# Unread matrix products in TensorE's waits: a two-layer decoder with DeltaNet, RWKV-7 and retention on one core

## The chip, the core and the metric

The kernel runs on one core of a Trainium2 chip. The core has five engines that run programs of their own and meet at semaphores: TensorE (PE in the profile; its weight loads are the row PEld), VectorE (DVE), ScalarE (ACT), GpSimd (POOL) and SyncE (SP), which issues the transfers of weights. TensorE multiplies a stationary operand of up to 128 rows and columns with a moving one of up to 512 columns and writes to PSUM, which has eight banks of 128 partitions by 512 float32. All data here is float32. The metric is the device time of one execution in microseconds (us), as a median over runs.

## The reference

One inference step over 256 prompt tokens (one sequence) and 8 x 4 decode tokens, 288 in all. Each of the two layers does:

```
h = rmsnorm(x);  z = h @ w_in                      # columns of three head groups
DeltaNet  (6 heads x 64): conv, l2-norm, chunks of 64 tokens:
    u = u0 - kcd @ S;  o = q_dec @ S + qk @ u;  S = S * g_last + k_dec^T @ u
RWKV-7    (6 heads x 64): the same chunk form with a vector decay, v k^T added to S
retention (4 heads, 32 x 64): rotary q and k, masked q k^T v, state update
x += concat(o_dn, o_rw, o_rt) @ w_out
x += swiglu(rmsnorm(x))          # layer 0: dense; layer 1: top 2 of 8 experts
```

The prompt starts from zero states and has four chunks of 64 tokens; each decode sequence of 4 tokens starts from a given state. Outputs are the tokens' results and all new states.

## The kernel before

Each engine's program is written out by hand in the order in which it is to run, one layer after the other; nothing plans or reorders it. TensorE's program for one layer is the list of calls at the end of `block.tensor`: norm transposes, input projection, then the mixing stage: DeltaNet's tiles and triangular inverses, its four chunks with RWKV's preparation between them, DeltaNet's decode step (`sample_chunks(l, 0)`), RWKV's tiles and inverses, its four chunks and decode step (`sample_chunks(l, 1)`), retention, the output projection, and at last the dense block or the experts.

PSUM banks go round: `fill(pe, key)` gives the next of the eight banks and makes TensorE wait until its user eight fills earlier has freed it; the last product into a bank raises its `full` semaphore, another engine reads it and raises `free`. `freed(pe, key)` makes TensorE wait until the reader of an earlier fill is done, and `wait` waits for a signal of another engine. `mm` is one product; `tr` a transpose by way of the identity `ident`, which lies in the constants `C` like masks and tables.

One chunk c of a group (y is 0 for DeltaNet, 1 for RWKV) is `chunk_reads` and `chunk_outputs`. The first multiplies by the state S (banks `WS`), from which VectorE makes U (its signal is `U_ok`). The second multiplies queries by S (bank `OI`), then waits for U and makes the state update (bank `S`) and the output (bank `O`). VectorE adds the update to S and signals `S_ok`, for which the next chunk's reads wait. Each product there has 64 rows and 64 columns; heads alternate between two halves of the partitions. `chunk_inputs` makes a tile's W and U0; for RWKV it has an extra product XV, which VectorE copies to `AV` before U0 is made.

`sample_chunks` does the decode tokens: 48 products with 8 columns each read the states (bank `SU`); ScalarE copies the result to `USO` and signals `USO_ok`; three transposes (bank `SUT`) turn it; VectorE subtracts and signals `U_ok`; the products into bank `O` follow. The tile of decode tokens has 32 rows.

`retention` rotates q and k with two products (banks `rot`); VectorE makes the rotated values (`rot_ok`); the transposes of three tiles follow (banks `rtn`), scores (`rtp`), RWKV's decode states, group means and variances, retention's outputs (`rto`, `rtc`), its prompt state (`rts`) and its decode state (`rtss`), which waits per head for GpSimd's spread values (`rtX_ok`). Then `out_projection` goes ahead with its first products.

Of the kernel before, what the change touches and what calls it, by code (L numbers as in the profile page):

```python
# [177 lines left out]
def trunk(nc, x_in, consts, route_consts, pcol, rw_w2a2, rw_g2, rw_w0, ln_final, router, w_in, w_out, ffn, moe,  # L178
          conv_state, shift_state, dn_state, rw_state, rt_state,
          y_out, conv_out, shift_out, p_dn, p_rw, p_rt, s_dn, s_rw, s_rt):  # L180
    with ExitStack() as ctx:
# [13 lines left out]
        def wait(eng, signal, layer, unit):  # L195
            eng.wait_ge(signal.sem, signal.at(layer, unit))
# [57 lines left out]
        C = sb("C", CN)  # L254
# [16 lines left out]
        U0 = above_ring(H, HD)  # L271
# [4 lines left out]
        S = sb("S", 2, 3, HD)  # L276
# [77 lines left out]
        ident = cst("ident")  # L354
# [127 lines left out]
        def fill(pe, *key):  # L482

            b, turn = len(fills) % 8, len(fills) // 8
            assert key not in fills, key
            fills[key] = (b, turn)
            if turn:
                pe.wait_ge(bank_free[b], turn)
            return banks[b], bank_full[b]
# [7 lines left out]
        def freed(eng, *key):  # L497

            b, turn = fills[key]
            eng.wait_ge(bank_free[b], turn + 1)  # L500

        def mm(pe, out, lhsT, rhs, start=True, stop=True):
            return nc.tensor.matmul(out, lhsT, rhs, start=start, stop=stop, skip_group_check=True)  # L503

        def tr(pe, out, in_):
            n = in_.shape[0]
            return nc.tensor.transpose(out, in_, ident[0:n, 0:n])  # L507
# [5 lines left out]
        def halves(t):  # L513

            if t == 2:
                return [slice(0, 32)]
            return [slice(0, 64), slice(64, 128)]
# [72 lines left out]
        def _(pe):  # L590
# [183 lines left out]
            def chunk_inputs(l, y, t):  # L774

                w = width(t)
                TT = inverse_memory(t)[0]
                freed(pe, l, y, "XT", t, LEVELS[t] - 1)
                if y:
                    wait(pe, natb_ok, l, t)  # L780
                    for k in range(2):
                        for odd in range(2):
                            freed(pe, l, 1, "products", t, k, odd)
                    b, full = fill(pe, l, "XV", t)
                    for x, h, odd, p in heads():
                        for r in halves(t):
                            i = mm(pe, b[r, h * HD:(h + 1) * HD], products(1, t, 1, x, 1)[r, :], nat[t][r, 2, h, :])
                    i.then_inc(full, 1)
                else:
                    for name in ("dnk", "dnv"):  # L790
                        freed(pe, l, name, t)
                rows = halves(t)[1:] if t == 0 else halves(t)
                parts = [fill(pe, l, y, "W", 2 * t + (len(halves(t)) - len(rows)) + k) for k in range(len(rows))]
                for x, h, odd, p in heads():
                    s = half(h)[0]
                    for r, (b, full) in zip(rows, parts):
                        i = mm(pe, b[s, p * w:(p + 1) * w], nat[t][r, 0, h, :], TT[r, x, :])
                        if x == H - 1:
                            i.then_inc(full, 1)
                if y:  # L800
                    freed(pe, l, "XV", t)
                v = AV if y else nat[t][:, 2, :, :]
                b, full = fill(pe, l, y, "U0", t)
                for x, h, odd, p in heads():
                    for r in halves(t):
                        i = mm(pe, b[r, h * HD:(h + 1) * HD], TT[r, x, :], v[r, h, :])
                i.then_inc(full, 1)

            def chunk_reads(l, y, c):

                t, cc = c // 2, c % 2
                rows = slice(64 * cc, 64 * cc + 64)
                cols = slice(CHUNK * c, CHUNK * (c + 1))
                st = S[:, y, :, :]
                if c:
                    freed(pe, l, y, "W", c)
                    wait(pe, S_ok, l, y * 4 + c - 1)
                    pair = [fill(pe, l, y, "WS", c, odd) for odd in range(2)]
                    for x, h, odd, p in heads():
                        s = half(h)[0]  # L820
                        b, full = pair[odd]
                        i = mm(pe, b[rows, p * HD:(p + 1) * HD], Q[s, p, 3, cols], st[s, p, :])
                        if p == 2:
                            i.then_inc(full, 1)

            def chunk_outputs(l, y, c):

                t, cc = c // 2, c % 2
                rows = slice(64 * cc, 64 * cc + 64)
                cols = slice(CHUNK * c, CHUNK * (c + 1))  # L830
                st = S[:, y, :, :]
                if c:
                    b, full = fill(pe, l, y, "OI", c)
                    for x, h, odd, p in heads():
                        s = half(h)[0]
                        i = mm(pe, b[s, p * CHUNK:(p + 1) * CHUNK], st[s, p, :], Q[s, p, 0 if y else 2, cols])
                    i.then_inc(full, 1)
                if c % 2 == 0:
                    freed(pe, l, y, "U0", t)
                if c:  # L840
                    wait(pe, U_ok, l, y * 4 + c - 1)
                b, full = fill(pe, l, y, "S", c)
                for x, h, odd, p in heads():
                    out = b[half(h)[0], p * HD:(p + 1) * HD]
                    if y:
                        mm(pe, out, nat[t][rows, 3, h, :], nat[t][rows, 2, h, :], stop=False)
                    i = mm(pe, out, nat[t][rows, 1, h, :], U[t][rows, h, :], start=not y)
                i.then_inc(full, 1)
                b, full = fill(pe, l, y, "O", c)
                for x, h, odd, p in heads():  # L850
                    out = b[half(h)[0], p * CHUNK:(p + 1) * CHUNK]
                    if y:
                        mm(pe, out, nat[t][rows, 2, h, :], products(1, t, 1, x, 0)[rows, :], stop=False)
                    i = mm(pe, out, U[t][rows, h, :], products(y, t, 0, x, 0)[rows, :], start=not y)
                i.then_inc(full, 1)

            def sample_chunks(l, y):
                freed(pe, l, y, "W", 4)
                wait(pe, ss_in, l, y)
                b, full = fill(pe, l, y, "SU")  # L860
                for q in range(NB):
                    cols = slice(SEQ + DS * q, SEQ + DS * (q + 1))
                    for x, h, odd, p in heads():
                        s = half(h)[0]
                        both = Q[s, p, 0:4:3, cols] if y else Q[s, p, 2:4, cols]
                        out = b[s, p * 64:(p + 1) * 64].rearrange("p (a b) -> p a b", a=2)[:, :, DS * q:DS * (q + 1)]
                        i = mm(pe, out, SS[s, p, q, :], both)
                i.then_inc(full, 1)
                wait(pe, USO_ok, l, y)
                b, full = fill(pe, l, y, "SUT")  # L870
                for p in range(3):
                    i = tr(pe, b[0:32, p * P:(p + 1) * P], USO[:, p, 1, :])
                i.then_inc(full, 1)
                wait(pe, U_ok, l, y * 4 + 3)
                b, full = fill(pe, l, y, "O", 4)
                for x, h, odd, p in heads():
                    out = b[half(h)[0], p * 32:(p + 1) * 32]
                    if y:
                        mm(pe, out, nat[2][0:32, 2, h, :], products(1, 2, 1, x, 0)[0:32, :], stop=False)
                    i = mm(pe, out, U[2][0:32, h, :], products(y, 2, 0, x, 0)[0:32, :], start=not y)  # L880
                i.then_inc(full, 1)
# [14 lines left out]
            def retention(l):  # L896
                wait(pe, z_ok, l, 29)
                for k in range(2):
                    b, full = fill(pe, l, "rot", k)
                    mm(pe, b[:, 0:NT], cst("rot"), rtz[:, k, :]).then_inc(full, 1)  # L900
                wait(pe, rot_ok, l, 0)
                for t, (t0, n) in enumerate(TILES):
                    b, full = fill(pe, l, "rtn", t)
                    for k, src in enumerate([aT[:, 2, t0:t0 + n], rtz[:, 2, t0:t0 + n], rtz[:, 3, t0:t0 + n]]):
                        i = tr(pe, b[0:n, k * P:(k + 1) * P], src)
                    i.then_inc(full, 1)
# [46 lines left out]
                i.then_inc(full, 1)  # L953
                b, full = fill(pe, l, "rtss")
                for h in range(RT_H):
                    wait(pe, rtX_ok, l, h)
                    i = mm(pe, b[32 * h:32 * h + 32, :], Kn(2, h)[0:32, :], UX[0:32, h, :, :].rearrange("p a b -> p (a b)"))
                i.then_inc(full, 1)
# [1574 lines left out]
```

## Time and profile before

| | us |
|---|---|
| median of three runs | 2061.61 |
| lowest, highest | 2058.06, 2064.24 |
| the profiled execution | 2065.16 |
| its span, first to last instruction | 2063.6 |
| TensorE busy | 1922.0 (93%) |
| VectorE busy | 441.4 (21%) |
| ScalarE busy | 263.9 (13%) |
| GpSimd busy | 98.9 (5%) |
| TensorE on the chain that ended last | 89% |
| VectorE on that chain | 6% |

The mean granted TensorE clock of the execution is 0.921 of full speed. Matmuls are pipelined and their ends are modelled, so a busy TensorE isn't TensorE at its peak: the granted clock has to be read beside it. A float32 product of this kernel shows as two records. A row of the timeline merges like instructions that follow each other; its length goes from the first start to the last end, and the bracket behind it says how long the engine was idle before and what released it. In the chain of waits each piece is what the next one waited for.

### The profile page before, as it was taken

How to read it: one execution, taken by the hardware profiler on the slowest of the kernel's cores; microseconds unless marked ns; L12 is line 12 of the kernel's file. 1: busy time of each engine (PE TensorE's matmuls, PEld its weight loads, DVE VectorE, ACT ScalarE, POOL GpSimd, SP SyncE). 2: the span in 40 equal slices, each digit the busy share in tenths (PEclk: the TensorE clock that was granted, in tenths of full speed). 3: DMA queues.
4: the chain of work that ended last, by engine and by line, in shares of the span. 5: the costliest groups of instructions: out<-in, count | busy, mean ns of one | idle time of the engine just before them, and what ended most of it. 6: DMA issues, size and time to landing. Idle time of an engine off the chain costs nothing.

```text
span 2063.6 us, 38906 instructions
## 1 busy us (share of the span) xinstructions
PE 1922.0 (93%) x17956; PEld 1055.4 (51%) x17956; DVE 441.4 (21%) x951; ACT 263.9 (13%) x600; POOL 98.9 (5%) x121
## 2 busy tenths in 40 slices
PE   7998787999999899887797999999999999999994
PEld 5768575566666577766556233333333333333331
DVE  2235454310000313456433100000000000000012
ACT  1142311110000112431121000100000000000010
POOL 0000003000000000001210000000000000000000
PEclk9998785899999999787686999999999999999997
DMA  6320002152232233000127999999999999999981
GB/s 222 116 65 3 1 35 79 62 214 123 122 123 92 92 113 98 2 3 35 32 74 288 364 382 394 408 394 405 391 410 401 406 395 411 390 412 401 402 373 55
DMA packets 64666, 453.40 MB, mean 220 GB/s; under 512 B 6160, under 2 KB 35152, under 8 KB 40048
## 3 DMA queue, kind: packets, MB, share of 16 engines
q1 hardware_dynamic: 58624, 431.17, 52.6%
q0 software_dynamic: 5456, 19.50, 2.6%
q8 instruction: 144, 2.36, 0.5%
q14 instruction: 26, 0.21, 0.0%
q10 hardware_dynamic: 416, 0.16, 0.0%
HBM read 440.82 MB, written 9.99 MB: 218 GB/s over the span
## 4 chain that ended last, share of the span: by engine, by line
PE 89%; DVE 6%; DMA 1%; issue 1%; POOL 1%; ACT 1%; DVEq 0%; SPq 0%; POOLq 0%; ACTq 0%
PE bank L503 86%; DVE ring L1245 2%; PE bank L507 2%; PE bank L1124 1%; POOL ring L511 1%; DVE work L1245 1%; DMA work<-hn_rows,slot_token 1%; DVE work L1248 0%; DVE hT L1245 0%; DMA ring<-ffn_dram 0%; DMA work<-y_rows,token_row 0%; DMA X<-x_in_dram 0%; ACT work L1949 0%; DVE X L1245 0%; DVE X L1915 0%
## 5 line engine op out<-in xcount | busy, mean ns | idle before, releaser
L503 PE MATMUL bank<-ring,hT 128*32 128x384 f32 (+3 forms) x6528 | 686.2, 534 | 0.9 <-DVE hT L1245 0.7
L503 PEld LDWEIGHTS bank<-ring,hT 128*32 128x32 f32 (+1 forms) x6528 | 255.7, 114 | 424.4 <-issue 402.6
L503 PE MATMUL bank<-hT,ring 128*128 128x288 f32 (+1 forms) x1664 | 420.5, 415 | 2.9 <-DMA ring<-ffn_dram 2.1
L503 PE MATMUL bank<-ring,work 128*32 128x512 f32 (+4 forms) x3168 | 391.4, 570 | 0.0
L503 PEld LDWEIGHTS bank<-hT,ring 128*128 128x128 f32 (+1 forms) x1664 | 319.7, 193 | 107.0 <-issue 15.2
L1245 DVE TENSOR_TENSOR work<-work,bank 128x384 f32<-128x384 f32 (+2 forms) x142 | 79.7, 561 | 809.0 <-ACT work L2158 550.6
L503 PEld LDWEIGHTS bank<-ring,work 128*32 128x32 f32 (+3 forms) x3168 | 130.3, 116 | 238.0 <-issue 234.9
L503 PE MATMUL bank<-ring 64*64 64x64 f32 (+10 forms) x1152 | 85.2, 311 | 18.2 <-POOLq L2359 10.3
L1932 ACT ACTIVATE ring<-bank 128x32 f32<-128x32 f32 (+7 forms) x142 | 42.3, 332 | 347.4 <-PE bank L503 272.0
L2158 ACT ACTIVATE work<-bank 128x512 f32<-128x512 f32 (+1 forms) x48 | 26.1, 544 | 419.7 <-PE bank L503 419.7
L503 PEld LDWEIGHTS bank<-ring 64*64 64x64 f32 (+6 forms) x1152 | 58.4, 161 | 38.7 <-POOLq L2359 15.5
L511 POOL TENSOR_TENSOR ring<-ring,C 32x512 f32<-32x512 f32 x36 | 44.0, 1244 | 375.8 <-DVE ring L1245 336.9
L1932 ACT ACTIVATE work<-bank 128x384 f32<-128x384 f32 (+2 forms) x62 | 29.9, 523 | 235.7 <-PE bank L1124 216.5
L507 PE MATMUL bank<-C,work 128*128 128x128 f32 (+3 forms) x214 | 33.9, 311 | 27.4 <-ACT work L1949 19.2
L503 PE MATMUL bank<-work 64*64 64x64 f32 x1728 | 55.2, 220 | 0.0
L1824 DVE COPY hT<-bank 128x512 f32<-128x512 f32 x8 | 5.5, 692 | 230.8 <-PE bank L503 230.8
L507 PE MATMUL bank<-C,ring 128*128 128x128 f32 (+1 forms) x84 | 21.2, 413 | 35.7 <-DVEq L1526 22.8
L503 PEld LDWEIGHTS bank<-work 64*64 64x64 f32 x1728 | 52.6, 136 | 1.0
L503 PE MATMUL bank<-work,ring 64*64 64x64 f32 (+1 forms) x1120 | 49.0, 243 | 0.0
L2394 POOL DMA_DIRECT2D y_rows<-hT x8 | 4.5, 556 | 869.1 <-DVE hT L1828 869.1
L1245 DVE TENSOR_TENSOR ring<-ring 128x384 f32<-128x384 f32 (+5 forms) x42 | 32.0, 774 | 65.0 <-ACTq L1974 54.7
L507 PEld LDWEIGHTS bank<-C,work 128*128 128x128 f32 (+3 forms) x214 | 27.2, 168 | 33.4 <-issue 14.3
(230 smaller groups left out, 1041.7 us busy)
## 6 DMA issues: line engine op xcount, KB each, us to landing
ring<-moe_dram SPq DMA_DIRECT2D x168, 2048.0 KB, 10.8
ring<-ffn_dram SPq DMA_DIRECT2D x22, 1536.0 KB, 12.8
ring<-w_in_dram SPq DMA_DIRECT2D x16, 1536.0 KB, 6.9
ring<-w_out_dram SPq DMA_DIRECT2D x4, 1536.0 KB, 6.8
ring<-w_in_dram SPq DMA_DIRECT2D x2, 1152.0 KB, 5.4
ring<-w_in_dram SPq DMA_DIRECT2D x2, 1072.0 KB, 5.3
ring<-w_out_dram SPq DMA_DIRECT2D x2, 1024.0 KB, 5.0
C<-consts_dram SPq DMA_DIRECT2D x1, 1912.5 KB, 14.4
```

The source lines that it names most:

```text
L503: return nc.tensor.matmul(out, lhsT, rhs, start=start, stop=stop, skip_group_check=True)
L507: return nc.tensor.transpose(out, in_, ident[0:n, 0:n])
L511: return eng.tensor_tensor(out, over(src, NB, 1), over(cst("bmask", rows=32), HD, 2), MUL)
L1124: i = nc.tensor.transpose(banks[bank][:, c * P:(c + 1) * P], hid_e[:, g, c * P:(c + 1) * P], ident)
L1245: return V.tensor_tensor(out, a, b, op)
L1824: V.tensor_copy(y_exp[:, 512:], banks[Y_BANKS[1]][:, :]).then_inc(y_ready, 1)
L1932: return A(out, in_, ACT.Copy)
L2158: A(hid_e[:, g, 0:n], banks[g][:, 0:n], ACT.Silu).then_inc(up_silu, 1)
L2394: pool.dma_start(to[at:at + CAP, 0:512], y_exp[0:CAP, 0:512]).then_inc(y_saved, 16)
```

## The change

A helper `keep_busy` issues one or more products of a square of the identity with columns of the constants, into a bank that `fill` has just given. Nobody reads the result: the real products into the same bank start anew and overwrite it. It is called at seven places, behind the bank's `fill`, which moves ahead of the wait for another engine where it stood behind it:

- `chunk_inputs` for RWKV: 256 columns ahead of the wait for XV's reader (the bank of U0);
- `chunk_reads`, chunks 1 to 3 of both groups: 256 columns ahead of the waits for W's reader and S;
- `chunk_outputs`, chunks 1 to 3 of both groups: 256 columns ahead of the wait for U;
- `sample_chunks`, both groups: two of 256 columns ahead of the wait for `USO_ok`, two ahead of the wait for U;
- `retention`: four of 512 columns ahead of the wait for `rot_ok`, with the first tile's bank;
- `retention`, decode state: three of 512 columns ahead of the first head's wait.

The identity's square is 64 x 64 in the chunks (32 x 32 for the decode tile's inputs), 32 x 32 in the decode steps and ahead of the decode state, 64 x 64 ahead of `rot_ok`.

```diff
--- before.py
+++ after.py
@@ -502,6 +502,11 @@
         def mm(pe, out, lhsT, rhs, start=True, stop=True):
             return nc.tensor.matmul(out, lhsT, rhs, start=start, stop=stop, skip_group_check=True)
 
+        def keep_busy(pe, bank, src, to, n, times=1):
+
+            for _ in range(times):
+                mm(pe, bank[to, 0:n], ident[src, src], C[src, 0:n])
+
         def tr(pe, out, in_):
             n = in_.shape[0]
             return nc.tensor.transpose(out, in_, ident[0:n, 0:n])
@@ -797,10 +802,11 @@
                         i = mm(pe, b[s, p * w:(p + 1) * w], nat[t][r, 0, h, :], TT[r, x, :])
                         if x == H - 1:
                             i.then_inc(full, 1)
+                b, full = fill(pe, l, y, "U0", t)
                 if y:
+                    keep_busy(pe, b, halves(t)[0], halves(t)[0], 256)
                     freed(pe, l, "XV", t)
                 v = AV if y else nat[t][:, 2, :, :]
-                b, full = fill(pe, l, y, "U0", t)
                 for x, h, odd, p in heads():
                     for r in halves(t):
                         i = mm(pe, b[r, h * HD:(h + 1) * HD], TT[r, x, :], v[r, h, :])
@@ -813,9 +819,10 @@
                 cols = slice(CHUNK * c, CHUNK * (c + 1))
                 st = S[:, y, :, :]
                 if c:
+                    pair = [fill(pe, l, y, "WS", c, odd) for odd in range(2)]
+                    keep_busy(pe, pair[0][0], slice(0, 64), rows, 256)
                     freed(pe, l, y, "W", c)
                     wait(pe, S_ok, l, y * 4 + c - 1)
-                    pair = [fill(pe, l, y, "WS", c, odd) for odd in range(2)]
                     for x, h, odd, p in heads():
                         s = half(h)[0]
                         b, full = pair[odd]
@@ -837,9 +844,10 @@
                     i.then_inc(full, 1)
                 if c % 2 == 0:
                     freed(pe, l, y, "U0", t)
+                b, full = fill(pe, l, y, "S", c)
                 if c:
+                    keep_busy(pe, b, rows, slice(0, 64), 256)
                     wait(pe, U_ok, l, y * 4 + c - 1)
-                b, full = fill(pe, l, y, "S", c)
                 for x, h, odd, p in heads():
                     out = b[half(h)[0], p * HD:(p + 1) * HD]
                     if y:
@@ -866,13 +874,15 @@
                         out = b[s, p * 64:(p + 1) * 64].rearrange("p (a b) -> p a b", a=2)[:, :, DS * q:DS * (q + 1)]
                         i = mm(pe, out, SS[s, p, q, :], both)
                 i.then_inc(full, 1)
+                b, full = fill(pe, l, y, "SUT")
+                keep_busy(pe, b, slice(0, 32), slice(0, 32), 256, 2)
                 wait(pe, USO_ok, l, y)
-                b, full = fill(pe, l, y, "SUT")
                 for p in range(3):
                     i = tr(pe, b[0:32, p * P:(p + 1) * P], USO[:, p, 1, :])
                 i.then_inc(full, 1)
+                b, full = fill(pe, l, y, "O", 4)
+                keep_busy(pe, b, slice(0, 32), slice(0, 32), 256, 2)
                 wait(pe, U_ok, l, y * 4 + 3)
-                b, full = fill(pe, l, y, "O", 4)
                 for x, h, odd, p in heads():
                     out = b[half(h)[0], p * 32:(p + 1) * 32]
                     if y:
@@ -898,9 +908,11 @@
                 for k in range(2):
                     b, full = fill(pe, l, "rot", k)
                     mm(pe, b[:, 0:NT], cst("rot"), rtz[:, k, :]).then_inc(full, 1)
-                wait(pe, rot_ok, l, 0)
                 for t, (t0, n) in enumerate(TILES):
                     b, full = fill(pe, l, "rtn", t)
+                    if t == 0:
+                        keep_busy(pe, b, slice(0, 64), slice(0, 64), 512, 4)
+                        wait(pe, rot_ok, l, 0)
                     for k, src in enumerate([aT[:, 2, t0:t0 + n], rtz[:, 2, t0:t0 + n], rtz[:, 3, t0:t0 + n]]):
                         i = tr(pe, b[0:n, k * P:(k + 1) * P], src)
                     i.then_inc(full, 1)
@@ -953,6 +965,7 @@
                 i.then_inc(full, 1)
                 b, full = fill(pe, l, "rtss")
                 for h in range(RT_H):
+                    keep_busy(pe, b, slice(0, 32), slice(0, 32), 512, 0 if h else 3)
                     wait(pe, rtX_ok, l, h)
                     i = mm(pe, b[32 * h:32 * h + 32, :], Kn(2, h)[0:32, :], UX[0:32, h, :, :].rearrange("p a b -> p (a b)"))
                 i.then_inc(full, 1)
```

## Rows read from the trace of the kernel before

**Rows 1.** The page, part 2: granted clock in 40 slices, tenths of full speed
```profile
PEclk9998785899999999787686999999999999999997
```

**Rows 2.** Stages: stretch, length, TensorE busy (records), granted clock, DMA share, GB/s
```profile
280.00:300.00 20.00, 19.69 (x636) 1.00 0.02 4
...
300.00:320.00 20.00, 18.57 (x420) 0.70 0.01 2
...
320.00:340.00 20.00, 12.79 (x141) 0.53 0.25 79
```

**Rows 3.** The same columns around three falls of the clock, 2 us each
```profile
216.00:218.00 2.00, 0.61 (x22) 1.00 0.00 0
...
218.00:220.00 2.00, 1.80 (x39) 0.81 0.00 0
...
306.00:308.00 2.00, 2.00 (x55) 1.00 0.04 8
...
308.00:310.00 2.00, 2.00 (x24) 0.50 0.00 0
...
340.00:342.00 2.00, 2.00 (x12) 1.00 0.00 0
...
342.00:344.00 2.00, 2.00 (x8) 0.53 0.00 0
```

**Rows 4.** Timeline: start, length, engine, line, tiles, shape, records [idle before <- releaser]
```profile
347.27 3.68 PE L503 MATMUL bank<-ring 32*64 32x512 f32 x8 [2.69 <-POOLq L2359]
...
350.88 3.25 PE L503 MATMUL bank<-hT,C 128*128 128x288 f32 x6
...
356.88 1.72 PE L503 MATMUL bank<-work,C 128*128 128x288 f32 x6 [0.27 <-DVE work L1245]
...
370.54 6.96 PE L503 MATMUL bank<-ring,hT 128*128 128x384 f32 x12
...
378.30 4.03 PE L503 MATMUL bank<-ring,hT 128*128 128x384 f32 x12
```

**Rows 5.** The chain that ended last: start, length, what; DeltaNet chunks 1 and 2
```profile
215.97 1.39 DVE ring L1494 x3
...
222.91 4.73 PE bank L503 x30
```

**Rows 6.** Timeline of DeltaNet chunks 1 and 2: TensorE's wait, VectorE's pair
```profile
218.20 2.98 PE L503 MATMUL bank<-ring 64*64 64x64 f32 x48 [1.59 <-DVEq L1434]
...
219.96 2.14 DVE L1245 TENSOR_TENSOR ring<-ring 128x864 f32<-128x864 f32 x2
```

**Rows 7.** Timeline of the decode steps: reads, transposes, read products
```profile
240.77 3.33 PE L503 MATMUL bank<-ring,SS 64*64 64x8 f32 x93
...
244.51 0.82 PE L507 MATMUL bank<-C,ring 128*32 128x128 f32 x3 [0.42 <-ACT ring L1932]
...
245.97 0.85 PE L503 MATMUL bank<-Rs_dn,ring 32*64 32x32 f32 x12 [0.63 <-DVE ring L1245]
...
318.81 5.31 PE L503 MATMUL bank<-ring,SS 64*64 64x8 f32 x93
```

**Rows 8.** Timeline of the RWKV chunks: chunk inputs, chunks 0 to 3
```profile
299.70 0.92 PE L503 MATMUL bank<-AV,work 64*64 64x64 f32 x24 [0.31 <-DVE AV L1541]
...
302.72 1.61 PE L503 MATMUL bank<-ring 64*64 64x64 f32 x48
...
305.53 3.19 PE L503 MATMUL bank<-ring 64*64 64x64 f32 x72 [0.49 <-DVEq L1434]
...
310.07 0.79 PE L503 MATMUL bank<-S,ring 64*64 64x64 f32 x9
...
314.27 0.36 PE L503 MATMUL bank<-S,ring 64*64 64x64 f32 x1
```

**Rows 9.** Timeline of retention: rotated transposes, prompt and decode state products
```profile
335.30 2.18 PE L507 MATMUL bank<-C,ring 128*128 128x128 f32 x9 [5.57 <-DVEq L1555]
...
368.07 2.54 PE L503 MATMUL bank<-ring 128*32 128x64 f32 x24
```

## The prediction

> **What bounds the kernel now.** I read the page first, then the stages, then the chain of waits and the timeline of the stretches that the change touches. The page's row of granted clock [rows 1] has two dips, one per layer: the chunk chains, the decode step and retention. TensorE is on the chain there most of the time, so it loses by the lower level and by waits that VectorE ends.
>
> When does the clock fall? Rows 3 show three falls. In 216 to 218 TensorE worked 0.61 of 2.00 us and the clock is down before 220. In 306 to 308 it worked all of 2.00 us on 64-row products, after an idle 0.49 us [rows 8], and has half the clock from 308 on. In 340 to 342 it worked all of 2.00 us, on 32-row retention products, and lost it as well. So being busy alone doesn't hold it; what TensorE is busy with counts.
>
> **What the change adds.** Per layer 23 unread products of 256 columns and 7 of 512: 3 in the RWKV chunk inputs, 12 in the six chunks with a predecessor (two each), 8 in the two decode steps, 4 ahead of the rotated transposes and 3 ahead of retention's decode state. A bank wait moves ahead of another wait at each place; the bank was last used eight fills earlier and the next real product needed it anyway, so I price that at nothing, and if a bank came late it would be late before, too. TensorE keeps its order, so an unread product delays all behind it by what the wait in front of it doesn't cover.
>
> Price of one: the trace counts two records per product. Twelve 384-column records take 4.03 us at full clock, so a 256-column product is 4.03/6 x 256/384 = 0.45; six 288-column records take 1.72 at full and 3.25 at half clock, 0.51 and 0.96 for 256 columns with the last one's tail [rows 4]. I take 0.44 and 0.88 (twice that for 512 columns: 0.88 and 1.76); the tail versions are the upper ends.
>
> Now place by place, in one layer; the second repeats it.
> 1. DeltaNet chunk 1: two products, 0.88 at full clock. VectorE is busy on token-shift work to 217.36 [rows 5] and TensorE then idles 1.59 us [rows 6]. Cost 0.
> 2. DeltaNet chunk 2: again two. VectorE's pair of multiplications runs 219.96 to 222.10 [rows 6] and its subtraction for this chunk follows only then, so at full clock both are hidden. If the clock holds, the next piece of the chain, 30 records in 4.73 us at half clock [rows 5], becomes 24 small ones (half of 48 in 1.61, 0.8 [rows 8]) and six of 288 columns (1.72 [rows 4]): 2.5. Gain 2.2, and VectorE's key products start that much sooner.
> 3. DeltaNet chunk 3: the state is long ready, nothing covers the first product: +0.44. The second lies under VectorE's subtraction.
> 4. Decode step, DeltaNet: 2 products at half clock are 1.76 against 0.42 us of idle, 2 more 1.76 against 0.63 [rows 7]. Idle counts from a modelled end, so a product starts some 0.15 to 0.2 us sooner: +1.2 and +0.9. Behind them wait the transposes, the read product, and VectorE's next keys: all on the chain. At full clock 0.46 + 0.25 = 0.7; with tails at half clock 2.8.
> 5. RWKV chunks: in the chunk inputs 0.44 against 0.31 us of idle [rows 8], 0 to 0.13 each; I take 0. Chunk 1 +0.44 for its first product; the second lies in the 0.49 us [rows 8]. Chunks 2 and 3 last 4.20 us each at half clock (310.07 to 314.27); the same chunk at full clock lasts 2.81 (302.72 to 305.53) [rows 8]. If the clock holds: 2.81 + 0.44 instead of 4.20, a gain of 0.95 each. The decode read behind them then takes 3.33 instead of 5.31 [rows 7], 2.0 less. Together -3.5. If it doesn't: +0.88 each for the first product, some 0.5 for the second, 0.6 in the short tile's chunk inputs, +0.44 in chunk 1: +3.8.
> 6. Decode step, RWKV: as 4, +2.1.
> 7. Ahead of the rotated transposes: 4 x 1.76 = 7.0 at half clock against 5.57 us of idle [rows 9]; with the tail +1.2. At full clock 3.5, hidden.
> 8. Ahead of retention's decode state: 3 x 1.76 = 5.3 at half clock, and no idle at all: the state products stand in one row with those ahead of them, 24 records in 2.54 us, and the output projection follows at 370.54 [rows 4, 9]. Full cost; at full clock 2.6.
>
> Does the clock hold? In 2 and 5 I lean to yes. The falls there followed idle stretches between groups of 64-row products, while the inverses' 64-row products, in pairs on both halves of the partitions, held 1.00 through 280 to 300 [rows 2]; unread products in the gaps bring the one closer to the other. In 4, 6 and 8 I say no: those products are 32 rows high, and 340 to 344 shows the clock lost in the middle of such work without a gap [rows 3]. Those of 7 are 64 rows high, but meet half the clock, and the RWKV chunks, nearly without gaps, didn't bring it back after 308: the 0.70 of 300 to 320 is 8 us at full clock and 12 at half [rows 2, 3].
>
> **A rule that differs.** The Trainium skill, TensorE: Matmul & The Clock Gate, section Why this matters for your kernels, says that the clock drops mid-kernel when long idle gaps lie between bursts, and wants none. By that rule filled gaps would hold it wherever they are filled. The trace disagrees at 308 and 342, where no long gap came before. By the rule the sum is that of the second rival below.
>
> **Sum.** Per layer 0 - 2.2 + 0.44 + 2.1 - 3.5 + 2.1 + 1.2 + 5.3 = +5.4; two layers +10.9. The profiled execution took 2065.2 us (its span and 1.6 around it) and would take 2076; it lies 3.6 above the median of 2061.6, from which I forecast **2072 us**. Own range 2066 to 2080.
>
> **Rivals.**
> - *The clock doesn't hold anywhere.* The unread products then only add: 0 + 0.44 + 2.1 + 3.8 + 2.1 + 1.2 + 5.3 = 14.9 per layer, and 1.4 in the first layer's place 2, where the clock is already down: +31, **2093**. For it: 64-row S and output products alone didn't hold it at 308. Against: the idle before them is filled.
> - *It holds wherever a wait is filled* (faster). Then places 4 and 6 cost 0.7 each, 7 nothing, 8 2.6, and what follows speeds up: the first output products 6.96 to 4.03 (-2.9), the group means 3.25 to 1.72 (-1.5), the state products 3.68 to half (-1.8) [rows 4]: 0 - 2.2 + 0.44 + 0.7 - 3.5 + 0.7 + 2.6 - 6.2 = -7.5 per layer, **2047**. It decides from the point where 32-row products keep the clock. Against: 342.
> - *The chunks hold it and it lasts into retention* (no change): the stretch of full clock that place 5 saves reaches the second decode step and a later one place 8, so that 6 costs 0.7, 7 nothing and 8 2.6: +0.2 per layer, **2062**. For it: falls come late after their cause. Against: the decode read's 8-column products end the full clock by themselves in the DeltaNet decode step.
>
> **How the numbers follow.** Forecast 0.42, clock nowhere held 0.20, held everywhere 0.18, lasting into retention 0.20. About 0.3% (6.2 us) is what a measurement can tell from no change: below 2055.4 is faster, above 2067.8 slower. Slower: 0.35 of the forecast's 0.42 and the first rival's 0.20, 0.55. Faster: 0.17 of the second rival and 0.05 of the third, 0.22. Within: 0.07 + 0.01 + 0.15 = 0.23. The range 2052 to 2094 takes in the first and third rival and leaves out most of the second.
>
> **What would show it.** Right: granted clock near 1.00 from the second RWKV chunk to the decode read, chunks of some 3.2 us, DeltaNet bonus products at full clock; still half the clock from the first decode transposes on, the idle of 0.42, 0.63 and 5.57 gone with unread products reaching past their ends, and some 5 us of them between retention's prompt state and its decode state. Wrong: half the clock in chunks 2 and 3 as now (2093), or full clock in the transposes, retention and the first output products (2047). A changed time in the dense block or the experts would mean that something else moved.

## The result, and the profile after

The changed kernel takes 2075.96 us, the median of four runs (2071.43 to 2077.05); beside it the kernel before took 2062.3 (four runs, 2058.06 to 2064.24). The ratio is 1.0065, with a 95% interval of 1.0043 to 1.0087: slower, by some 13.7 us. The profiled execution of the changed kernel is the shortest of its four, 2071.43 us.

The page after: span, engines, and the granted clock in 40 slices, which answers to [rows 1].

```profile
span 2069.9 us, 39120 instructions
PE 1950.4 (94%) x18076; PEld 1051.4 (51%) x18076; DVE 437.4 (21%) x951; ACT 263.8 (13%) x600; POOL 97.8 (5%) x121
PEclk9998886999999899887687999999999999999997
```

The two dips are still there. TensorE is busy 28 us more (1950.4 for 1922.0) and the span is only 6.3 longer (2069.9 for 2063.6): 22 us of its idle time are gone. The mean granted clock went from 0.921 to 0.927.

Stages and 2 us windows after, TensorE (stretch, length, busy and records, granted clock, DMA share, GB/s); they answer to [rows 2, 3].

```profile
216.00:218.00 2.00, 1.47 (x29) 1.00 0.00 0
218.00:220.00 2.00, 1.56 (x41) 1.00 0.00 0
...
300.00:320.00 20.00, 19.34 (x461) 0.93 0.01 3
...
308.00:310.00 2.00, 2.00 (x40) 1.00 0.00 0
...
320.00:340.00 20.00, 19.44 (x86) 0.56 0.26 79
```

In the DeltaNet chunks (216 to 220) the clock now holds where it stood at 0.81, and in the RWKV chunks it holds over 308, so that 300 to 320 has 0.93 for 0.70. From 320 to 340, the decode step and the start of retention, TensorE is busy 19.44 of 20 us where it was busy 12.79, and still has 0.56: full of work at the lower level.

The timeline after (start, length, engine, line, tiles, shape, records, idle before), the first layer, then three rows of the second. Line 503 is a product, 512 a transpose; `bank<-C` with 256 or 512 columns is an unread product, and the row of four products with `hT,C` stands behind the first output products.

```profile
238.07 2.94 PE L503 MATMUL bank<-ring,SS 64*64 64x8 f32 x93
240.94 1.05 PE L503 MATMUL bank<-C 32*32 32x256 f32 x4
...
242.46 1.91 PE L503 MATMUL bank<-C 32*32 32x256 f32 x4
244.30 0.85 PE L503 MATMUL bank<-Rs_dn,ring 32*64 32x32 f32 x12
...
298.38 0.92 PE L503 MATMUL bank<-AV,work 64*64 64x64 f32 x24
...
315.29 3.63 PE L503 MATMUL bank<-ring,SS 64*64 64x8 f32 x93
318.85 1.91 PE L503 MATMUL bank<-C 32*32 32x256 f32 x4
320.69 0.82 PE L512 MATMUL bank<-C,ring 128*32 128x128 f32 x3
321.44 1.91 PE L503 MATMUL bank<-C 32*32 32x256 f32 x4
...
326.94 7.09 PE L503 MATMUL bank<-C 64*64 64x512 f32 x8
333.95 2.18 PE L512 MATMUL bank<-C,ring 128*128 128x128 f32 x9
...
364.45 0.45 PE L503 MATMUL bank<-ring 128*32 128x64 f32 x16
364.83 4.28 PE L503 MATMUL bank<-C 32*32 32x512 f32 x5
...
371.61 5.95 PE L503 MATMUL bank<-ring,hT 128*128 128x384 f32 x12
377.40 1.13 PE L503 MATMUL bank<-hT,C 128*128 128x288 f32 x4
...
1050.24 0.68 PE L503 MATMUL bank<-ring 128*32 128x64 f32 x16
...
1057.81 5.89 PE L503 MATMUL bank<-ring,hT 128*128 128x384 f32 x12
1063.54 1.13 PE L503 MATMUL bank<-hT,C 128*128 128x288 f32 x4
```

The idle brackets of [rows 7] (0.42, 0.63) and [rows 9] (5.57) are gone; the unread products run past the end of each, and the next real work stands right behind them.

The chain of waits after (start, length, what): VectorE's token-shift piece ahead of DeltaNet chunk 1 (L1507; L1494 before) and chunk 2's 30 records, each in both layers, and VectorE behind the first decode step.

```profile
216.21 1.39 DVE ring L1507 x3
...
223.09 2.58 PE bank L503 x30
...
245.51 4.46 DVE ring L1258 x6
...
895.71 1.39 DVE ring L1507 x3
...
902.60 4.74 PE bank L503 x30
```

VectorE's same pieces in the chain of before, first layer and second (the token-shift piece of the first layer is in [rows 5]):

```profile
247.18 5.31 DVE ring L1245 x6
...
899.75 1.39 DVE ring L1494 x3
```

The row behind the first output products, in the timeline of before, both layers:

```profile
377.33 1.13 PE L503 MATMUL bank<-hT,C 128*128 128x288 f32 x4
...
1056.82 1.13 PE L503 MATMUL bank<-hT,C 128*128 128x288 f32 x4
```

**Where the time went.** Five stretches, from rows of both traces, first layer:

- DeltaNet chunk 2, the 30 records: 4.73 before [rows 5], 2.58 after: -2.15. In the second layer they take 4.74: nothing gained.
- DeltaNet decode step, from the end of the state reads to the end of the read product: 244.10 to 246.82 before [rows 7], 241.01 to 245.15 after, 2.72 to 4.14: +1.42. The first pair of unread products still ran at full clock there (1.05 us, the second pair 1.91). In the second layer, with both pairs at half clock, it is +2.48.
- RWKV, from the U0 products [rows 8] to the end of the decode read: 299.70 to 318.81 + 5.31 [rows 7], 24.42 before; 298.38 to 315.29 + 3.63, 20.54 after: -3.88. Second layer 24.39 to 20.87, -3.52.
- From there to the end of the rotated transposes: 324.12 to 335.30 + 2.18 [rows 9], 13.36 before; 318.92 to 333.95 + 2.18, 17.21 after: +3.85. Second layer +3.86. With the four 64-row products ahead of the transposes TensorE was busy 8.00 of 8.00 us from 326 to 334, and the granted clock stayed at 0.50.
- Retention's state products to the output projection: 368.07 to 370.54 [rows 4, 9], 2.47 before; 364.45 to 371.61, 7.16 after: +4.69. Of that 1.01 comes back in the first output products (6.96 [rows 4] to 5.95). In the second layer the same is 1048.13 to 1050.26 before, 1050.24 to 1057.81 after: +5.44, with 0.83 back.

These five are not the whole of a layer. From the token-shift piece to the row behind the first output products the first layer takes 161.36 us before (215.97 [rows 5] to 377.33) and 161.19 after (216.21 to 377.40): no change. The second takes 157.07 before (899.75 to 1056.82) and 167.83 after (895.71 to 1063.54): +10.8. In between, 4.1 us are gained (522.42 before, 518.31 after).

### The profile page after: what moved, and what is told of

Read it like the earlier page. It is cut to its first block, busy times and chain, and to the rows that moved or that the text cites. A ratio compares the mean times of both kernels' runs of the same rounds, so it can differ in the third digit from the quotient of the medians.

```text
span 2069.9 us, 39120 instructions
## 1 busy us (share of the span) xinstructions
PE 1950.4 (94%) x18076; PEld 1051.4 (51%) x18076; DVE 437.4 (21%) x951; ACT 263.8 (13%) x600; POOL 97.8 (5%) x121
## 4 chain that ended last, share of the span: by engine, by line
PE 90%; DVE 5%; DMA 1%; POOL 1%; issue 1%; ACT 1%; DVEq 0%; SPq 0%; POOLq 0%; ACTq 0%
PE bank L503 87%; PE bank L512 2%; DVE ring L1258 2%; PE bank L1137 1%; POOL ring L516 1%; DVE work L1258 1%; DMA work<-hn_rows,slot_token 1%; DVE work L1261 0%; DVE hT L1258 0%; DMA ring<-ffn_dram 0%; DMA work<-y_rows,token_row 0%; DMA X<-x_in_dram 0%; ACT work L1962 0%; DVE U L1258 0%; DVE X L1258 0%
## 5 line engine op out<-in xcount | busy, mean ns | idle before, releaser
L503 PEld LDWEIGHTS bank<-ring 64*64 64x64 f32 (+6 forms) x1152 | 54.1, 151 | 39.9 <-issue 16.7
L503 PE MATMUL bank<-C 64*64 64x64 f32 (+5 forms) x240 | 66.9, 419 | 0.0
## 6 DMA issues: line engine op xcount, KB each, us to landing
ring<-moe_dram SPq DMA_DIRECT2D x168, 2048.0 KB, 10.9
```

## The experiments

All are the changed kernel with calls of `keep_busy` left out or resized; the diffs are against it, and each `fill` that the change moved stays moved. "The RWKV stretch" is from the U0 products to the end of the decode read, as above: 24.42 us before, 20.54 after. Each ratio is against the kernel before, run beside them: 2064.71 us (23 runs) for `e1` to `e4`, 2063.92 (28) for `e5` to `e8`, and 2064.08 (18) for `e9` to `e11`, which ran on another chip than `e1` to `e8`.

### Only the chunks: `e1_chunks_only`

```diff
                 b, full = fill(pe, l, y, "SUT")
-                keep_busy(pe, b, slice(0, 32), slice(0, 32), 256, 2)
...
                 b, full = fill(pe, l, y, "O", 4)
-                keep_busy(pe, b, slice(0, 32), slice(0, 32), 256, 2)
...
                     if t == 0:
-                        keep_busy(pe, b, slice(0, 64), slice(0, 64), 512, 4)
...
-                    keep_busy(pe, b, slice(0, 32), slice(0, 32), 512, 0 if h else 3)
```

> Only the unread products of the chunks remain (chunk inputs, reads, outputs; 64 rows high but for the decode tile's); those of the decode steps and retention are gone. Theory A, the chunks' products hold the clock and pay, the rest costs: 2062 - 8, some 2054, with the granted clock near 1.00 from RWKV chunk 2 to the decode read in both layers. Rival B, they hold nothing on average and the held stretches of the one trace are an accident of it: the products only add, 2062 + 8, some 2070.

Measured: 2054.15 us (12 runs, 2051.89 to 2062.86), ratio 0.9967 (0.9951 to 0.9982). The timeline of this kernel, the RWKV stretch:

```profile
298.03 0.91 PE L503 MATMUL bank<-AV,work 64*64 64x64 f32 x24
...
314.94 3.70 PE L503 MATMUL bank<-ring,SS 64*64 64x8 f32 x93
```

The stretch is 20.61 us, as in the whole change. So the chunk part by itself makes the kernel faster, by 0.33% of 2062, some 7 us. By the prediction's places 2, 3 and 5 it should be -5.3 per layer, -10.5; the profile shows the gain of place 2 in one layer only, and the runs scatter over 11 us.

### Only the rest: `e2_rest_only`

```diff
-                    keep_busy(pe, b, halves(t)[0], halves(t)[0], 256)
-                    keep_busy(pe, pair[0][0], slice(0, 64), rows, 256)
-                    keep_busy(pe, b, rows, slice(0, 64), 256)
```

> Only the unread products of the decode steps and retention remain. Theory A: 2062 + 21 (two layers of 2.1 + 2.1 + 1.2 + 5.3), some 2083, with half the clock in retention. Rival B, the chunks are what costs: some 2068. Rival C, filled waits keep the clock whatever fills them: below 2062.

Measured: 2081.47 us (6 runs, 2079.91 to 2085.65), ratio 1.0093 (1.0072 to 1.0114), +19. Places 4, 6, 7 and 8 of the prediction add to 10.7 per layer, 21.4. The two halves of the change add up: 1.0093 and 0.9967 make 1.0060, and the whole has 1.0065. The change is slower since its decode and retention products cost nearly three times what its chunk products bring. The moved `fill` calls hold nothing by themselves: the stretch is 24.69 us here (second layer 24.71), and chunk 2's 30 records take 4.74 in both layers.

### Without the products ahead of the decode state: `e3_no_decode_state`

```diff
-                    keep_busy(pe, b, slice(0, 32), slice(0, 32), 512, 0 if h else 3)
```

> The changed kernel without the three products of 512 columns ahead of retention's decode state. Theory A: they have no wait to hide in and stood for 5.3 us per layer, so 2076 - 10.6, some 2065. If they pay for themselves by a clock that is kept for the output products, it is slower than the changed kernel: 2078 or more. If TensorE isn't what the chain waits for there: unchanged, 2076.

Measured: 2077.0 us (6 runs, 2069.6 to 2078.74), ratio 1.0063 (1.0040 to 1.0086): no faster than the whole change, though a cost was taken away. Its timeline, first layer:

```profile
296.21 0.92 PE L503 MATMUL bank<-AV,work 64*64 64x64 f32 x24
...
317.26 5.31 PE L503 MATMUL bank<-ring,SS 64*64 64x8 f32 x93
```

Its windows (columns as above):

```profile
300.00:306.00 6.00, 5.70 (x136) 1.00 0.01 3
306.00:320.00 14.00, 14.00 (x218) 0.52 0.01 2
```

Here the same chunk products did not hold the clock: 0.52 from 306 on, and a stretch of 26.36 us instead of 20.54 (second layer 27.80 instead of 20.87). Nothing ahead of it in the layer differs from the changed kernel. So whether the chunks keep the clock isn't settled by the program alone; what was saved at place 8 was lost in the chunks. It isn't this one execution alone: its six runs have a mean granted clock of 0.919 to 0.923, the changed kernel's four 0.923 to 0.927. Why this program lost it more often is open. As a test of place 8 it decides nothing, and the next one replaces it.

### Only the products ahead of the decode state: `e5_decode_state_only`

Of the seven calls only the last is kept.

```diff
-                    keep_busy(pe, b, halves(t)[0], halves(t)[0], 256)
-                    keep_busy(pe, pair[0][0], slice(0, 64), rows, 256)
-                    keep_busy(pe, b, rows, slice(0, 64), 256)
-                keep_busy(pe, b, slice(0, 32), slice(0, 32), 256, 2)
-                keep_busy(pe, b, slice(0, 32), slice(0, 32), 256, 2)
-                        keep_busy(pe, b, slice(0, 64), slice(0, 64), 512, 4)
```

> Only the three products of 512 columns ahead of retention's decode state, nothing else added. By the segments of the traces so far (from retention's cross products to the output projection 7 to 10 us without them, 11 to 15 with them, about 1 us given back behind) they cost some 3.5 us per layer: before + 7. By the timed pair so far (with and without them 1.0065 and 1.0063 of before) they cost nothing: before, within 3 us. By my prediction: before + 10.6.

Measured: 2071.62 us (7 runs, 2067.57 to 2076.09), ratio 1.0043 (1.0025 to 1.0061), 8.9 us (5.2 to 12.6). The timeline of this kernel, first layer:

```profile
364.59 0.45 PE L503 MATMUL bank<-ring 128*32 128x64 f32 x16
364.97 4.05 PE L503 MATMUL bank<-C 32*32 32x512 f32 x5
...
371.50 6.18 PE L503 MATMUL bank<-ring,hT 128*128 128x384 f32 x12
```

State products to output projection is 6.91 for 2.47, +4.44, and the output products take 6.18 for 6.96. Place 8 costs, and nothing before it in the layer is needed for that: three products in front of a wait that is already over.

### Only the products ahead of U: `e4_outputs_only`

```diff
-                    keep_busy(pe, b, halves(t)[0], halves(t)[0], 256)
-                    keep_busy(pe, pair[0][0], slice(0, 64), rows, 256)
...
                     keep_busy(pe, b, rows, slice(0, 64), 256)
```

The calls in the decode steps and retention go as well.

> Only the one product per chunk ahead of the wait for U remains (6 per layer); it lies in idle time and costs nothing. If it holds the clock by itself (theory A in its strong form): 2062 - 10, some 2052. If holding the clock takes the second product ahead of the reads too: 2062, within 3 us, and half the clock in RWKV chunks 2 and 3 as before the change.

Measured: 2058.77 us (12 runs, 2055.21 to 2065.38), ratio 0.9978 (0.9964 to 0.9992). In the profile the RWKV stretch is 23.15 us for 24.42 in the first layer and 23.99 for 24.39 in the second, so the clock was held for a small part of it. Place 2, by contrast, held in both layers (30 records in 2.58 us, a gain of 2.15 each), which is more than the 1.27 and 0.40 of the RWKV stretch. One 64-row product per chunk holds less than two in the RWKV chunks, by these rows; the intervals of the two ratios overlap.

### The chunks, with products of 32 rows: `e6_chunks_32_rows`

As `e1_chunks_only`, with the same count and columns, on a 32 x 32 square.

```diff
-                    keep_busy(pe, pair[0][0], slice(0, 64), rows, 256)
+                    keep_busy(pe, pair[0][0], slice(0, 32), slice(rows.start, rows.start + 32), 256)
-                    keep_busy(pe, b, rows, slice(0, 64), 256)
+                    keep_busy(pe, b, slice(rows.start, rows.start + 32), slice(0, 32), 256)
```

> As the kernel with the chunks' products alone (0.9967 of before), but each of them 32 rows and 32 columns of the array instead of 64, with the same 256 moving columns and so the same duration. If it matters how much of the array an unread product fills, the clock falls in the RWKV chunks as before: before + 0 to + 8, with RWKV chunks 1 to the decode read in 16 to 18 us as in the runs that lost the clock. If it only matters that the wait is filled: 0.997 of before, and 12.7 us there.

Measured: 2072.6 us (9 runs, 2070.37 to 2075.82), ratio 1.0045 (1.0032 to 1.0058). Its windows (columns as above):

```profile
300.00:310.00 10.00, 10.00 (x242) 0.98 0.01 3
310.00:320.00 10.00, 10.00 (x111) 0.50 0.01 2
```

Its timeline, the RWKV stretch:

```profile
299.29 0.91 PE L503 MATMUL bank<-AV,work 64*64 64x64 f32 x24
...
322.53 5.31 PE L503 MATMUL bank<-ring,SS 64*64 64x8 f32 x93
```

TensorE is busy for the whole of both windows, with the waits filled at least as well as with 64 rows, and the clock falls to 0.50. The stretch is 28.55 us, 4.1 more than before; the prediction had +3.8 for a clock not held. Filling the wait isn't enough to hold the clock: the same columns on 64 rows give 0.9967, on 32 rows 1.0045. The runs without a trace agree: the mean granted clock of these nine is 0.918 to 0.922, that of the twelve of `e1_chunks_only` 0.924 to 0.932. It isn't a strict rule, though: in the second layer place 2 held here too (30 records in 2.58 us). The square's rows and columns were changed together, here and in all that follow, so which of the two counts was not tried.

### The chunks, with products of 128 rows: `e7_chunks_128_rows`

```diff
-                    keep_busy(pe, b, rows, slice(0, 64), 256)
+                    keep_busy(pe, b, slice(0, 128), slice(0, 128), 256)
```

and likewise ahead of the reads and of U0.

> The chunks' products on all 128 rows and columns, with the same 256 moving columns. If filling more of the array holds the clock more surely: 0.995 to 0.997 of before, and the runs in a narrower band (with 64 rows 8 of 12 lay within 2051.9 and 2054.9, the others up to 2062.9). If the 64 rows were enough already: 0.9967. If the longer weight load costs on the way: slower than the one with 64 rows by 2 or more.

Measured: 2057.11 us (12 runs, 2054.22 to 2061.89), ratio 0.9967 (0.9955 to 0.9980). Place 2 held in both layers in its profile, and the RWKV stretch is 23.79 us. The windows 306 to 308 and 312 to 318 have 1.00, 308 to 312 have 0.56 and 0.58. So more rows in every wait were no better than 64 rows. They also take longer: ahead of the second tile's U0, at full clock, the products with U0 begin 0.63 us behind the start of the unread one (298.71 to 299.34), on 64 rows 0.48 (299.83 to 300.31 in `e1_chunks_only`). The profiled run is the slowest of the twelve (2061.89).

### Only the products ahead of U, 128 rows: `e9_outputs_128`

```diff
-                    keep_busy(pe, b, halves(t)[0], halves(t)[0], 256)
-                    keep_busy(pe, pair[0][0], slice(0, 64), rows, 256)
-                    keep_busy(pe, b, rows, slice(0, 64), 256)
+                    keep_busy(pe, b, slice(0, 128), slice(0, 128), 256)
```

The calls in the decode steps and retention go as well.

> Only the product ahead of the wait for U, in each chunk with a predecessor, on 128 rows and columns instead of 64 (6 per layer). It lies in idle time, so it should cost nothing, and with more of the array filled it should hold the clock where 64 rows did it only in part (0.9978): 0.995 to 0.996 of before. If the product ahead of the reads is what holds it: 0.998.

Measured: 2048.91 us (12 runs, 2045.57 to 2063.44), ratio 0.9948 (0.9926 to 0.9969). Its timeline:

```profile
296.64 0.91 PE L503 MATMUL bank<-AV,work 64*64 64x64 f32 x24 [0.40 <-DVE AV L1548]
...
310.71 0.70 PE L503 MATMUL bank<-C 128*128 128x256 f32 x2
...
312.81 3.36 PE L503 MATMUL bank<-ring,SS 64*64 64x8 f32 x93
...
327.50 2.15 PE L512 MATMUL bank<-C,ring 128*128 128x128 f32 x9 [5.58 <-DVEq L1562]
```

The stretch is 19.53 us (second layer 19.42), 4.9 less than before and 1.0 less than in the changed kernel, with idle 0.40 left ahead of U0. By these rows one 128-row product per chunk, ahead of U, does more than two 64-row ones (20.61 in `e1_chunks_only`) and than 128-row products in every wait (23.79 in `e7_chunks_128_rows`); what differs from the latter are the products ahead of the reads and of U0. The ratios go the same way (0.9948, 0.9967, 0.9967), but their intervals overlap at their ends and the trace of `e7_chunks_128_rows` is of its slowest run, so that the products ahead of the reads do harm is argued and not shown.

### The whole change on 128 rows: `e8_all_128_rows`

Each square is `slice(0, 128), slice(0, 128)`; counts and columns as in the changed kernel.

> The whole change with all its unread products on 128 rows and columns. If the height is what failed in the decode steps and retention: the clock comes back during the four products ahead of the rotated transposes and those ahead of the decode state, and it takes 2076 - 12, some 2064, or less. If the durations alone decide there: as the change, 2076 (within 4 us).

Measured: 2060.5 us (12 runs, 2055.7 to 2081.22), ratio 1.0000 (0.9974 to 1.0027). Its timeline, the products ahead of the rotated transposes:

```profile
333.12 3.60 PE L503 MATMUL bank<-C 128*128 128x512 f32 x8
339.96 1.31 PE L512 MATMUL bank<-C,ring 128*128 128x128 f32 x9 [3.24 <-DVEq L1568]
```

The four products take 3.60 us where on 64 rows they took 7.09, leave 3.24 us idle, and the transposes run at full clock, 1.31 for 2.18. The prediction had 7.0 at half clock and 3.5 at full for the four: behind the 128-row products of the decode step the clock was back before they began. So place 7 is free on 128 rows here and costs on 64. The runs spread over 25 us; the profiled one took 2068.38 us, and its first layer lost the clock in the RWKV chunks.

### The two good places: `e10_outputs_rotated_128`

The kernel of `e9_outputs_128`, with place 7 on 128 rows.

```diff
-                        keep_busy(pe, b, slice(0, 64), slice(0, 64), 512, 4)
+                        keep_busy(pe, b, slice(0, 128), slice(0, 128), 512, 4)
```

> As the one before, and the four products of 512 columns ahead of the rotated transposes on 128 rows too. In the kernel with all products on 128 rows that wait cost nothing (10.8 us from decode transposes to rotated transposes, as without products; 13.3 with the change's), because the clock came back within it. Then 0.5 to 2 us per layer are gained in the scores and states behind it: 0.993 to 0.996 of before. If the clock is lost again right behind: as the one before.

Measured: 2046.6 us (6 runs, 2045.64 to 2050.21), ratio 0.9924 (0.9899 to 0.9948): the lowest ratio of all, 15.7 us below the kernel before. Its timeline:

```profile
295.32 0.92 PE L503 MATMUL bank<-AV,work 64*64 64x64 f32 x24 [0.40 <-DVE AV L1549]
...
311.48 3.28 PE L503 MATMUL bank<-ring,SS 64*64 64x8 f32 x93
...
320.30 5.51 PE L503 MATMUL bank<-C 128*128 128x512 f32 x8
326.01 1.20 PE L512 MATMUL bank<-C,ring 128*128 128x128 f32 x9 [0.20 <-DVEq L1563]
```

The stretch is 19.44 us. The four products begin at half clock and end at full (5.51, between 7.0 and 3.5), still inside the idle 5.58 us of `e9_outputs_128`, and the transposes take 1.20 for 2.15. From the end of the decode reads to the end of these transposes it is 12.45 us for 13.48 in `e9_outputs_128`, in both layers; the clock is back at half by 332 to 334 (0.50). The intervals of the two ratios overlap, so what place 7 adds is shown by the traces and not by the times.

### 64 rows in the chunks, 128 ahead of the transposes: `e11_chunks_64_rotated_128`

The kernel of `e1_chunks_only`, with place 7 on 128 rows as above.

> The chunks' products as in the change (64 rows) and, of the rest, the four ahead of the rotated transposes alone, on 128 rows. Chunks alone gave 0.9967; the four should add nothing or give 0.5 to 2 us per layer: 0.994 to 0.997 of before. Against the one before it tells whether the products ahead of the reads are worth their 0.44 us each.

Measured: 2053.11 us (7 runs, 2040.67 to 2057.9), ratio 0.9931 (0.9901 to 0.9961). Three of the seven runs are at 2040.67 to 2046.04. In the profiled one (2053.36) the first layer's RWKV stretch lost the clock (27.78 us), the second's held it (20.94). Behind the four products the transposes take 1.20 us in both layers. So in all three kernels that have these four on 128 rows (this one, `e8_all_128_rows`, `e10_outputs_rotated_128`) the transposes take 1.20 to 1.31 us in both layers, and in all three that have them on 64 (the changed kernel, `e2_rest_only`, `e3_no_decode_state`) 2.18 in both. Its interval overlaps that of `e10_outputs_rotated_128`, so which is better isn't settled; the one with 128 rows spreads 4.6 us, this one 17.

## Why the prediction was right, and where not

It forecast 2072 and slower; measured was 2075.96. Both halves of its reasoning stand on the average over runs: the chunk products paid for themselves (`e1_chunks_only`, 0.9967), the decode and retention products did not and cost more (`e2_rest_only`, 1.0093). That the time came out within 4 us is in part luck: the forecast was 10.4 above the kernel before, and the medians of four runs differ by 13.7, the spans of the two profiled executions by 6.3.

**Place 1**, nothing predicted: the DeltaNet chunk 1 products lie in the wait, and 216 to 220 holds 1.00. **Place 2**, -2.2: -2.15 in the first layer, zero in the second, where the clock fell under chunk 2 as before. Here the step failed by half: "if the clock holds" was taken as a yes for both layers, and it is a chance. In the profiles it held in one layer of two in `e1`, `e3`, `e6`, `e9` and `e11`, too, in both in `e4`, `e7`, `e8` and `e10`, and in none in `e2` and `e5`, which have no products in the chunks. **Place 3**, +0.44: from chunk 3's first product to the decode reads it is 2.13 us before (238.64 to 240.77) and 2.56 after (235.51 to 238.07), +0.43, and +0.44 in the second layer.

**Place 4**, +2.1: +1.42 and +2.48 up to the read product. Behind it VectorE's six operations took 4.46 for 5.31 us, but that was not kept: from their start to RWKV's U0 products it is 52.52 us before (247.18 to 299.70) and 52.87 after (245.51 to 298.38), and 51.68 and 51.67 in the second layer. **Place 5**, -3.5: -3.88 and -3.52. `e6_chunks_32_rows` gave the other branch, too, +4.1 for a predicted +3.8. **Places 6 and 7**, 2.1 + 1.2 = 3.3: +3.85 and +3.86. **Place 8**, 5.3: +4.69 and +5.44, of which 1.01 and 0.83 come back in the output products; alone it is 8.9 for both layers where 10.6 stood. The prediction left out that products at full speed would be met sooner behind it.

**What the sum left out** is the clock in stretches that the change doesn't touch. In the first layer the tile work ahead of DeltaNet's chunk 3 (231.12 to 238.64 before, 229.15 to 235.51 after) gained 1.2 us, and retention from the end of the rotated transposes to the state products (337.48 to 368.07 before, 336.13 to 364.45 after) gained 2.3; in the second layer that part of retention lost 2.4 (28.38 to 30.74). So neither layer was the +5.4 of the forecast: the first came out at -0.2, the second at +10.8, and that they add up to nearly its +10.9 is luck. The span grew by 6.3 only, since between the two the second layer's tiles, where the change has no products either, met a better clock. That stretch before, in a window (columns as above):

```profile
850.00:860.00 10.00, 8.88 (x186) 0.79 0.01 2
```

The same window after:

```profile
850.00:860.00 10.00, 7.04 (x181) 1.00 0.01 2
```

VectorE's first state operation of layer 2 came at 893.1 us for 897.1 before. The three other runs of the changed kernel are 3.6 to 5.6 us longer. Two of them have a mean granted clock of 0.923 for 0.927, the same as the profiled run of `e3_no_decode_state`; the third has 0.927 and is 3.6 longer all the same. They have no trace, so where they lost the time is not shown.

**The rivals.** Held nowhere (2093): refuted for this execution by 308 to 310 at 1.00, but `e3_no_decode_state` shows that the RWKV chunks can lose it with the same products, so it is a share of the executions, not a case that excludes the forecast. Held wherever a wait is filled (2047): refuted by 320 to 340, 19.44 us busy at 0.56, and most clearly by `e6_chunks_32_rows`, busy 10.00 of 10.00 at 0.50; 64 rows don't exclude it either (`e3_no_decode_state`, busy 14.00 of 14.00 at 0.52). This rival is the rule of the Trainium skill (TensorE: Matmul & The Clock Gate, Why this matters for your kernels), which wants no long idle gaps between bursts of products so that the clock doesn't drop. These traces show drops without such a gap: at 308 in the kernel before, behind 0.49 us of idle [rows 3, 8], and at 306 in `e3_no_decode_state`, where TensorE was busy 5.70 of the 6.00 us ahead of it. Lasting into retention (2062): not so on 64 and 32 rows, since 320 to 340 has 0.56 for 0.53; on 128 rows at place 7 it comes back by 326 in `e10_outputs_rotated_128`, for some 5 us.

**A reason that was too narrow.** The prediction had seen that 32-row work doesn't keep the clock ("what TensorE is busy with counts") and used it to say where the change fails. It did not ask what larger squares would do in the same waits; a program that follows from its own reading, larger squares and only in idle time, has 0.9924 and not 1.0065.

## What to carry to other kernels

Here unread products were worth their time where they lay inside idle time at the clock that they met, and where their square was large: one of 128 rows and columns ahead of U in each chunk and four ahead of the rotated transposes gave 0.9924. In all chunk waits, 64 rows and columns gave 0.9967 and 32 lost (1.0045). Ahead of a wait that is already over they are plain work, at half clock twice as much. Since whether the clock holds differs from run to run, such a change wants many runs of parts of it, not one trace of the whole.

## What was not expected of the hardware

- The square of an unread product counts at equal moving columns: the chunk products gave 1.0045 on 32 rows and columns, 0.9967 on 64 and 0.9967 on 128, and the whole change 1.0065 on 64 and 32, 1.0000 on 128. The four of 512 columns ahead of the rotated transposes left the clock at 0.50 on 64, with TensorE busy all the time; on 128 it was at 0.96 in their last 2 us (`e10_outputs_rotated_128`, 324 to 326). Which of rows and columns counts was not tried.
- The same program gets the clock or loses it: `e11_chunks_64_rotated_128` ran from 2040.67 to 2057.9 us and `e8_all_128_rows` from 2055.7 to 2081.22, while the kernel before ran from 2053.39 to 2068.2. The run's mean granted clock goes with it: 0.940 at 2040.67 and 0.930 at 2057.9 for the first, 0.930 at 2053.39 and 0.920 to 0.923 in the fourteen runs from 2062.83 up for the kernel before on the same chip.
- VectorE's six operations behind the first decode step took 4.46 us instead of 5.31 when they began 2.3 us behind the start of GpSimd's spreads instead of 1.2 (245.50 and 243.19 after, 247.17 and 246.00 before). That GpSimd's work beside them is the reason was not tried.
